# Identity products in TensorE's waits around the gated delta rule, and two embedding copies moved up

**Trace summary.** The page is one execution under the profiler, slowest core; times in us unless marked ns, Lnnn a source line. Parts: engine busy times, 40 slices in busy tenths (PEclk is TensorE's granted clock), DMA queues, the critical chain, the costliest instruction groups (busy, mean ns, idle before and its releaser), DMA issues. The chain is left out here.

```text
span 4056.9 us, 46747 instructions
## 1 busy us (share of the span) xinstructions
PE 3895.8 (96%) x17866; PEld 3094.0 (76%) x17866; DVE 2287.4 (56%) x3149; ACT 1543.7 (38%) x2242; POOL 491.6 (12%) x366
## 2 busy tenths in 40 slices
PE   8999989999999998999989999899999999999997
PEld 6888668888788865888877677788877667778886
DVE  5455765445544575645567643675576663376656
ACT  3224643223322464322343533343343444343333
POOL 1001720000000173100020022200010002220002
PEclk9999989999999998999999989999999999999999
DMA  4333103333233320333331100122233100022222
GB/s 148 99 96 112 58 21 99 95 98 108 88 99 96 109 66 16 101 98 95 109 106 63 37 6 1 51 93 100 95 106 104 53 32 1 6 73 99 94 99 78
DMA packets 87020, 315.02 MB, mean 78 GB/s; under 512 B 10016, under 2 KB 10400, under 8 KB 86176
## 3 DMA queue, kind: packets, MB, share of 16 engines
q1 hardware_dynamic: 83664, 302.43, 23.8%
q10 hardware_dynamic: 3152, 9.74, 0.7%
HBM read 307.94 MB, written 2.10 MB: 76 GB/s over the span
## 5 line engine op out<-in xcount | busy, mean ns | idle before, releaser
L381 ACT ACTIVATE wh<-raw 128x1024 fp32r<-128x1024 f32 x564 | 597.4, 1059 | 1632.6 <-PE ps L401 1318.5
L399 PE MATMUL ps<-xh,wh 128*128 128x512 f32 x2336 | 918.0, 393 | 16.6 <-DVE xl L464 9.9
L400 PE MATMUL ps<-xl,wh 128*128 128x512 f32 x2336 | 910.9, 390 | 0.0
L401 PE MATMUL ps<-xh,wl 128*128 128x512 f32 x2336 | 910.9, 390 | 0.0
L385 DVE TENSOR_TENSOR wl<-raw,wh 128x1024 fp32r<-128x1024 f32 x564 | 694.4, 1231 | 191.7 <-ACT wh L381 190.7
L399 PEld LDWEIGHTS ps<-xh,wh 128*128 128x128 f32 x2336 | 440.0, 188 | 112.6 <-issue 19.9
L400 PEld LDWEIGHTS ps<-xl,wh 128*128 128x128 f32 x2336 | 440.0, 188 | 94.5 <-issue 3.6
L401 PEld LDWEIGHTS ps<-xh,wl 128*128 128x128 f32 x2336 | 439.8, 188 | 91.9
L399 PE MATMUL ps<-fh,wh 128*128 128x512 f32 x1016 | 397.1, 391 | 4.0 <-DVE wl L385 4.0
L400 PE MATMUL ps<-fl,wh 128*128 128x512 f32 x1016 | 395.4, 389 | 0.0
L401 PE MATMUL ps<-fh,wl 128*128 128x512 f32 x1016 | 395.3, 389 | 0.0
(11 more groups left out here) (463 smaller groups left out, 5637.8 us busy)
## 6 DMA issues: line engine op xcount, KB each, us to landing
raw<-in_w SPq DMA_DIRECT2D x564, 512.0 KB, 3.5
con<-in_consts SPq DMA_DIRECT2D x1, 2052.5 KB, 14.2
h<-in_x SPq DMA_DIRECT2D x4, 512.0 KB, 7.3
p_t<-in_p ACTq DMA_DIRECT2D x4, 512.0 KB, 4.3
w1k<-in_w1c ACTq DMA_DIRECT2D x2, 1024.0 KB, 4.8
w1v<-in_w1c ACTq DMA_DIRECT2D x2, 1024.0 KB, 7.4
out<-h SPq DMA_DIRECT2D x8, 256.0 KB, 2.1
dup_k<-roped ACTq DMA_DIRECT2D x8, 128.0 KB, 3.6
```

Of the source, the lines that this page charges most:

```text
L381: nc.scalar.activation(wh[k % 2][:, :], raw[k % 4][:, :], ACT.Copy).then_inc(s["w_hi"], 1)
L399: nc.tensor.matmul(DB[k % 2][:, :], a, hi(q), start=(q == order[0]), stop=False)
L400: nc.tensor.matmul(DB[k % 2][:, :], a, lo(q), start=False, stop=False)
L401: last = nc.tensor.matmul(DB[k % 2][:, :], b, hi(q), start=False, stop=(q == order[-1]))
```

**Timings so far.**

- Runs: 4048.17, 4057.02, 4056.88 us; median 4056.88
- The profiled execution: 4058.68 us, its span 4056.9 us
- Mean granted TensorE clock: 0.97
- TensorE busy: 3895.8 us (96%)
- VectorE busy: 2287.4 us (56%)
- ScalarE busy: 1543.7 us (38%)
- GpSimd busy: 491.6 us (12%)

**Reference program.**

```python
for i in range(2):                                   # second block
    hn = rmsnorm(h, ln_mix[i])
    parts = split(hn @ w_in[i])                      # 6 delta-rule heads, 6 sparse, 4 stick-breaking
    o_gdn = gated_deltanet(...)                      # chunks of 64 tokens:
    #   lower = strict((k*beta) @ k.T * decay)
    #   u, w  = triangular_solve(lower, [v*beta, k*beta*exp(g)])
    #   scan over chunks: v_new = u - w @ state; o = (q*exp(g)) @ state + attn @ v_new
    #                     state = state*exp(g_last) + (k*exp(g_last-g)).T @ v_new
    o_nsa = native_sparse_attention(...)
    o_sb  = stick_breaking_attention(...)
    mix = concat([o_gdn, head_rmsnorm(o_nsa), head_rmsnorm(o_sb)])
    h = h + mix @ w_out[i]
    h = h + conv_ffn(rmsnorm(h, ln_ffn[i]), w_up[i], ffn_conv[i], w_down[i])
    h = h + sigmoid(rmsnorm(h, ln_ple[i]) @ w_ple_gate[i]) * rmsnorm(p[i] @ w_ple[i], ple_norm[i])
```

**Modification.** A helper, `pe_idle`, issues a number of 128x128 products of the identity with itself into a PSUM bank whose content nobody needs at that time. It is called before and after the last hand-over of the input stage (6 and 7 products), ahead of piece 10 of the first tile (14), at the last level of tiles 0 and 1 ahead of the last piece of the next tile (8 each), ahead of the last `pe_uw` (4) and behind it (8). On VectorE, the copies of embedding parts 0 and 1 move from behind the last gated head tile and the next weight split to ahead of both.

```diff
@@ -463,6 +463,10 @@
             scale = 1.0 if isinstance(gain, str) else gain[:, j:j + 1]
             nc.vector.scalar_tensor_tensor(lo[:, j, :], h[:, j, :], scale,
                                            hi[:, j, :].bitcast(F32), ALU.mult, ALU.subtract).then_inc(s["x_lo"], 1)
+
+        def pe_idle(bank, at_, count):
+            for _ in range(count):
+                nc.tensor.matmul(bank[:, at_:at_ + P], c("ident"), c("ident"), start=True, stop=True)
 
         def pe_stat(pe, s, g, group, acc=rstd):
 
@@ -2280,6 +2284,8 @@
                         pe_pre(pe, s, 0, i)
                     pe_sb(pe, s, 0)
                     for i in range(3, PIECES):
+                        if i == 10:
+                            pe_idle(DB[0], 0, 14)
                         pe_pre(pe, s, 0, i)
                     pe_sb(pe, s, 1)
                     for t in range(GT):
@@ -2302,9 +2308,18 @@
                                 pe_turned(pe, s, t, lv)
                             if t and 2 <= lv <= 4:
                                 pe_out(pe, s, t - 1, lv - 1)
+                            if more and lv == LEVELS:
+                                if t:
+                                    pe.wait_ge(s["s_state"], 6 * t)
+                                else:
+                                    pe.wait_ge(s["eg_ready"], 1)
+                                pe_idle(BK[2], 0, 8)
                             if more:
                                 pe_pre(pe, s, t + 1, 2 * lv - 1)
+                        if not more:
+                            pe_idle(BK[0], 0, 4)
                         pe_uw(pe, s, t)
+                    pe_idle(BK[0], 0, 8)
                     pe_out(pe, s, 2, 0)
                     pe_turn_head(pe, s, 0)
                     pe_new(pe, s, 2, 1)
@@ -2369,6 +2384,10 @@
                         .then_inc(s["hn_root"], 1)
                     act_hi(act, s, st, 6)
                     act_hi(act, s, st, 7)
+
+                def dve_ple(dve, s, st, n):
+                    dve.wait_ge(s[ple_mm(n)[0]], ple_mm(n)[1])
+                    nc.vector.tensor_copy(e_t[:, n, :], PLE_BANK[n % 2][:, :]).then_inc(s[ple_read(n)[0]], 1)
 
                 def dve_mix(dve, s, st):
                     v = nc.vector
@@ -2442,6 +2461,9 @@
                     dve.wait_ge(s["dve_step"], st.up("dve_step"))
                     dve_norm(dve, s, st, 7)
                     dve_lo(dve, s, st, 6)
+                    dve.wait_ge(s["o_mm"], 8)
+                    dve_ple(dve, s, st, 0)
+                    dve_ple(dve, s, st, 1)
                     dve_gate(dve, s, st, 7)
                     dve_lo(dve, s, st, 7)
 
@@ -2543,7 +2565,9 @@
                                     mm(BK[0][:, :], c("head_sum"), sq[:, q % 2, :], start=True, stop=True)\
                                         .then_inc(s["l2_mm"], 1)
                             pe_values(pe, s, ITEMS - 1)
+                            pe_idle(T_BANK, 0, 6)
                             post(len(posted) - 1)
+                            pe_idle(T_BANK, 0, 7)
                             pe.wait_ge(s["post_done"], len(posted))
                             pe.wait_ge(s["o_out"], 2 * NB)
                             pe_mix(pe, s)
@@ -2811,11 +2835,11 @@
                             post(len(posted) - 2)
                             post(len(posted) - 1)
                             dve_mix(dve, s, st)
-                            for n in range(DC):
-                                if n % 4 == 0:
-                                    dve_split(dve, s, st, 0, o + U2_PLE + n // 4 + 1)
-                                dve.wait_ge(s[ple_mm(n)[0]], ple_mm(n)[1])
-                                v.tensor_copy(e_t[:, n, :], PLE_BANK[n % 2][:, :]).then_inc(s[ple_read(n)[0]], 1)
+                            dve_split(dve, s, st, 0, o + U2_PLE + 1)
+                            for n in range(2, DC):
+                                if n == 4:
+                                    dve_split(dve, s, st, 0, o + U2_PLE + 2)
+                                dve_ple(dve, s, st, n)
                             for n in range(DC):
                                 u = o + U2_OUT + n
                                 if n == 0:
```

**After the run.** The kernel needs nearly the same time, 0.3% less.

The changed kernel takes 4044.77 us (median of 11 runs, 4039.12 to 4050.59) against 4053.89 us (11 runs, 4048.17 to 4062.37) before. The ratio is 0.997, 95% interval 0.996 to 0.9981: some 8 to 16 us faster, and 9.1 us between the medians, where 27 us were forecast. The time lies inside the stated range of 4010 to 4049 us, near its slow end. One run of a later kernel, the one without the opening's products, took 11579 us at a granted clock of 0.344 and is left out of its ratio.

The account below looks back on a forecast made before the run. TensorE was taken to bound the kernel where the change acts, at half clock for a good part. Terms of 8, 4, 3 and 4.5 made 19.5 us per layer, 39 for both; 70% gave 27, hence 4029 us (4010 to 4049).

Parts of the forecast that it names:

- the largest term: Opening: about 20 us of back-to-back products at half clock; 8 us a layer come off if the clock stays up.
- An identity product costs about 0.12 us at full clock and 0.23 us at half.: Cost of one filler product, from which 6, 7, 8, 4, 8 and 14 products were sized to fit their waits.
- The hand-over gives 4 us.: Hand-over between tiles, with waits of 0.57 and 1.50 us: filler keeps the clock up, 4 us a layer.
- The last solve and first state steps give 3 us.: Last solve, behind a 0.78 us wait, and first state steps: 3 us a layer if the clock stays up.
- The copies leave 4.5 us.: Embedding: part 2 starts at 2581.5 instead of 2585.15 us, later parts wait 1.3 us; about 4.5 us remain, part clock.
- 70% of it: Whole forecast: not all clock stretches expected to be held, so 27 us taken of 39 us for both layers.
- The doubt: Solve's 64-column products and 6-row pieces leave TensorE lightly used even without waits, so some clock stretches aren't held.
- a side branch: Clock falls anyway, products at 0.23 us overfill waits by about 3 us a layer: 4056 to 4060 us; no separate chance.

**Why the gain was a third of the forecast.**

**The outcome and its main cause.** The change was forecast to bring 27 us, to 4029 us, and brought about 9 us between the medians (ratio 0.997, 0.996 to 0.9981). That 4044.8 us still lies in the forecast's range of 4010 to 4049 us is due to the width of the range and not to the working. The forecast gave 0.83 to a gain of over 0.3%; the interval, 0.19 to 0.4%, lies on both sides of that. The step that failed is the largest term, 8 us a layer from a full clock in the opening, which was to hold once TensorE's waits there were filled. It was not there: the opening, from the input stage's last `gbuf` transposes to the second tile's first piece, became 1.1 and 1.9 us longer. Two causes:

- The waits were not what kept the clock down. With the two waits ahead of the stage (1.12 and 1.43 us) closed, the window 2350 to 2365 us shows TensorE busy for 15.00 us of 15.00 and the granted clock at 0.50 (1.2 GHz). With 40 more products of 6 rows put ahead of the stage's first piece, the clock fell to 0.51 some 3 us into them with TensorE busy throughout, and they took 13.5 us; with 40 of 128 rows and the same columns in that place it stayed at 1.0 (2.4 GHz) through all 40, 9.0 us, and fell only behind the stage's own first products, which have 6 and 64 rows. In the opening the waits only decided when it fell. Closing them put the fall from the first pieces into the logits: without the 14 products, but with the 6 and 7, the opening took 37.3 and 38.3 us against 40.2 and 39.3 before, 2.9 and 1.0 us less, not 8.
- The 14 products overfilled their wait. They took 5.4 us (first layer) and 5.1 us (second) where TensorE had waited 2.1 us. With these 14 alone taken out the kernel took 4033.9 us (ratio to the kernel before 0.9947, 0.9928 to 0.9966), 10.9 us below the changed one, and the opening was 4.0 and 2.9 us shorter.

What did bring time: with the two copies moved and no identity products at all the kernel took 4048.9 us, 8.7 us less than the kernel before beside it, and with the products outside the opening added 4040.2 us, another 8.7 us less. The opening's products took 4.6 us of that back (4044.8 us).

The Trainium skill, on its page TensorE: Matmul & The Clock Gate, section "What's actually happening", puts the clock down to how busy the array has been recently. By the busy time in the profile's rows this case doesn't agree: 15.00 of 15.00 us and still 0.50. Between the two kernels with 40 products, the busy time there was the same and the rows were not.

**"An identity product costs about 0.12 us at full clock and 0.23 us at half."** Wrong by a factor of two, and this is a misread row. "x16 ... 1.95 us" was divided by 16, but those 16 records were 8 products: one fp32 product is two records. The 14 products show as x28. One costs 0.23 us at full clock and 0.47 us at half. So 14 are 3.3 us even at full clock, and could not fit into 2.1 us. The Trainium skill, on its page FP8 and Floating Point Precision, section "TensorE Precision Notes", gives four passes through the array for true fp32; an estimate from that page, 128 columns times four at 2.4 GHz, is 0.21 us, and the 0.23 us measured fits.

**"The hand-over gives 4 us."** This is the last level of tile 1, where tile 2 takes over. Right there: from the second `pe_uw` to the third 49.8 us became 45.4 us, and 45.4 us stands in all 14 layers of the seven profiled kernels with the products. It is no fixed gain, though: in the kernel with only the copies moved one layer showed 45.39 us with no product at all, the other 51.38 us. Missed was the first hand-over, from tile 0 to tile 1, where the same 8 products are issued and no clock was lost at that place before: there they cost 1.3 us a layer (49.64 to 50.91 us). Whether they also keep a later fall away (see the sum) was not tested by a kernel without these 8 alone.

**"The last solve and first state steps give 3 us."** The stretch from the last solve to the state walk shrank by 1.67 us a layer (9.38 to 7.71). In the kernel with the copies alone it took 7.27 us in both layers, as the clock stood there by itself. So 0.44 us of product time is now paid in any case, and whether the products there or a clock fall that would have stayed away anyway gave the 1.67 us is not shown.

**"The copies leave 4.5 us."** The chain of waits behind the moved copies was right: the wait of 4.3 us shrank to 0.78 us, and new waits (1.80 and 2.07 us against 1.62 us) appeared behind the later weight split. The size was half: 17.89 to 15.54 us, 2.35 us a layer. Part of the forecast was clock, and in the first layer it fell again in these parts (the products of part 0 begin at 0.63 us each where they had taken 0.39 us). With no fall in this stretch it takes 14.2 us, as in one layer of the kernel without the 14, so 3.7 us is what it can give.

**The sum.** Forecast were 8 + 4 + 3 + 4.5 = 19.5 us a layer, then 70% of it. Measured in the first layer were -1.1 (opening), -1.3 (first hand-over), +1.5 (a fall of the clock before, between the hand-overs, 70.42 to 68.87 us, absent from the second layer), +4.4, +1.7, -0.1 and +2.35, together 7.5 us; in the second 5.2 us. These 12.7 us are from one execution of each kernel, and that of before was 4.8 us slower than its median. The +1.5 us was in no term of the forecast: a fall of the clock some 20 us behind the first hand-over, with TensorE busy throughout. It came in 2 of the 4 profiled layers of kernels without products at the first hand-over (70.42 and 70.50 us, against 68.89 and 68.92 us) and in none of the 14 layers with them. The doubt was placed rightly ("6-row pieces leave TensorE lightly used even without waits") but priced at 30% of everything instead of nearly all of the opening's term. The warning that overfilled waits could cost some 3 us a layer was a side branch; with products at 0.23 us even at full clock it was part of what came, though the 4056 to 4060 us of that branch did not.

**What stays open.** Nothing here shows how many full products among light ones would hold the clock: 22 in pairs did not, and the kernel took 4068.7 us. Nor was the part of the 64-row products told from that of the 6-row ones, or the number of rows from what the stationary operand holds. The two kernels with 40 products were run once each. About 2.5 us of the 10.9 us between the changed kernel and the one without the 14 lie outside the stage.

**What to carry to other kernels.**

Before filling a wait to keep TensorE's clock, look at what runs on both sides of it: here the clock fell among products of 6 and 64 rows with no wait at all (0.50 with TensorE busy for 15.00 us of 15.00), and filler ahead of them only moved the moment. Count records against calls before dividing a row's time, and size filler below the wait at the clock that stands there: 14 products in a 2.1 us wait cost 5.4 us, and leaving them out moved the time by as much as the whole change had. At the first hand-over, where the clock was not lost before, 8 products cost 1.3 us a layer at once.

**What the runs showed of the hardware that was not expected.**

- At equal columns and count and with TensorE busy throughout, 40 products of 6 rows took 13.5 us and lost the clock, 40 of 128 rows took 9.0 us and kept it.
- Clock that came back ahead of a wait was mostly lost behind it: behind the 14 products TensorE waited 2.61 us for the stick-breaking terms, and the 12 records that followed took 4.06 us, against 2.44 us in the first layer of the kernel without the 14. In that kernel's second layer they took 4.12 us behind a wait of 2.04 us, so the loss doesn't hang on the 14. Over the profiled layers of all kernels the 12 records took full-clock time behind waits of 1.19 to 1.61 us each time, and behind waits of 1.94 to 2.61 us in only 2 of 12; the 14 had lengthened this wait.
- The same code at the second hand-over took 45.4 us or 49.8 to 51.4 us in different layers of kernels without filler there, so one profile of such a stretch doesn't price it.
